# The conditioning product (56 blocks of w_ada times silu(c)): multiply and add on VectorE, sum over the partitions on TensorE

**Profiler page.** How to read it: one execution, slowest core, us unless ns; L and a number is a source line. 1 busy time by engine, 2 the same in 40 slices (tenths; PEclk the granted TensorE clock), 3 DMA queues, 4 the chain that set the end, 5 groups by cost and what they waited for, 6 DMA issues and landing times.

```text
span 3889.6 us, 47790 instructions
## 1 busy us (share of the span) xinstructions
PE 3337.7 (86%) x20372; PEld 2921.6 (75%) x20372; DVE 1956.3 (50%) x2620; ACT 1298.0 (33%) x1419; POOL 769.6 (20%) x311
## 2 busy tenths in 40 slices
PE   8898899999977699999968988798955778897887
PEld 6667499999966598999957878687843367886776
DVE  2232343333353543444554773536769934664476
ACT  0111133333422234443434344543420024343443
POOL 0000012222210112222211221011215411222122
PEclk9999899999988899999989998899977899998999
DMA  8443546565542445555533453143420233454342
GB/s 286 134 141 119 184 143 216 184 205 194 185 152 98 160 148 167 177 182 190 179 114 124 155 176 130 60 139 127 163 103 22 65 125 114 159 171 132 112 152 103
DMA packets 423093, 572.85 MB, mean 147 GB/s; under 512 B 9024, under 2 KB 363344, under 8 KB 422752
## 3 DMA queue, kind: packets, MB, share of 16 engines
q1 hardware_dynamic: 416928, 547.39, 42.6%
q0 software_dynamic: 5952, 22.39, 1.6%
HBM read 568.70 MB, written 1.05 MB: 146 GB/s over the span
## 4 chain that ended last, share of the span: by engine, by line
PE 62%; DVE 24%; ACT 7%; issue 5%; DMA 2%; POOL 1%; DVEq 0%; ACTq 0%; POOLq 0%
PE bank L482 14%; PE bank L483 14%; PE bank L484 14%; PE bank L485 13%; DVE ARENA L1795 5%; DVE ARENA L1807 4%; DVE ARENA L1802 4%; PE bank L535 4%; DVE parts L1782 4%; ACT parts L1282 3%; PE bank L490 2%; ACT ARENA L1290 1%; DVE X L1807 1%; DVE ARENA_R L1807 1%; ACT ARENA_R L1290 1%
## 5 line engine op out<-in xcount | busy, mean ns | idle before, releaser
L482 PE MATMUL bank<-ARENA_R,parts 128*128 128x256 f32 x4160 | 1191.7, 286 | 112.8 <-DVE parts L1782 39.2
L1074 POOL TENSOR_TENSOR parts<-ring,parts 128x2048 fp32r<-128x2048 f32 x137 | 636.1, 4643 | 2776.0 <-ACT parts L1282 2776.0
L483 PE MATMUL bank<-ARENA_R,parts 128*128 128x256 f32 x4160 | 1180.6, 284 | 0.0
L484 PE MATMUL bank<-ARENA_R,parts 128*128 128x256 f32 x4160 | 1179.8, 284 | 0.0
L1782 DVE TENSOR_TENSOR parts<-ring,parts 128x2048 fp32r<-128x2048 f32 x275 | 674.2, 2457 | 854.0 <-ACT parts L1282 854.0
L1282 ACT CAST parts<-ring 128x2048 fp32r<-128x2048 f32 x412 | 778.8, 1900 | 360.5 <-PE bank L484 327.6
L482 PEld LDWEIGHTS bank<-ARENA_R,parts 128*128 128x128 f32 x4160 | 797.0, 192 | 134.5 <-DVE parts L1782 46.1
L483 PEld LDWEIGHTS bank<-ARENA_R,parts 128*128 128x128 f32 x4160 | 797.1, 192 | 1.8
L484 PEld LDWEIGHTS bank<-ARENA_R,parts 128*128 128x128 f32 x4160 | 796.5, 191 | 0.0
L482 PE MATMUL bank<-parts,ARENA_R 128*128 128x512 f32 x1216 | 486.7, 400 | 26.5 <-DVE ARENA_R L1807 11.2
L483 PE MATMUL bank<-parts,ARENA_R 128*128 128x512 f32 x1216 | 482.3, 397 | 0.0
(11 more groups left out here) (144 smaller groups left out, 2632.4 us busy)
## 6 DMA issues: line engine op xcount, KB each, us to landing
ring<-in_ffn_w_up SPq DMA_DIRECT2D x88, 1024.0 KB, 5.2
ring<-in_moe_w_gate SPq DMA_DIRECT2D x64, 1024.0 KB, 5.5
ring<-in_moe_w_up SPq DMA_DIRECT2D x64, 1024.0 KB, 5.4
ring<-in_moe_w_down SPq DMA_DIRECT2D x64, 1024.0 KB, 5.1
ring<-in_w_ada SPq DMA_DIRECT2D x56, 1024.0 KB, 5.3
ring<-in_ffn_w_down SPq DMA_DIRECT2D x44, 1024.0 KB, 5.0
ring<-in_xa_wkv SPq DMA_DIRECT2D x32, 1024.0 KB, 5.4
ring<-in_a_w_in SPq DMA_DIRECT2D x16, 1024.0 KB, 5.5
```

The source lines that it names most:

```text
L482: eng.matmul(o, l.hi, r.hi, start=start, stop=False)
L483: eng.matmul(o, l.hi, r.lo, start=False, stop=False)
L484: return eng.matmul(o, l.lo, r.hi, start=False, stop=stop)
L1074: eng.tensor_tensor(p[:, 1, 0:size], w, p[:, 0, 0:size].bitcast(F32), ALU.subtract) \
```

**Starting point.**

| what | before |
|---|---|
| time, median of 3 runs (lowest to highest) | 3890.64 us (3890.63 to 3891.31) |
| profiled execution, its own time | 3891.42 us |
| its span in the trace | 3889.6 us |
| TensorE busy | 3337.7 us (86%) |
| VectorE busy | 1956.3 us (50%) |
| ScalarE busy | 1298.0 us (33%) |
| GpSimd busy | 769.6 us (20%) |
| TensorE, the w_ada products (line 535) | 210.3 us busy, 896 matmul instructions |
| chain that ended last | TensorE 62%, VectorE 24%, ScalarE 7% |
| of it, the w_ada products | 4% |

**Reference program.**

```python
cond = jax.nn.silu(c) @ w_ada + b_ada
mods = cond[:, :n_layer_mod].reshape(B, DEPTH, 2, 3, D)
kv_mod = cond[:, n_layer_mod:].reshape(B, 2, D)
...
shift, scale, gate = mods[:, layer, 0, 0], mods[:, layer, 0, 1], 1.0 + mods[:, layer, 0, 2]
h = modulate(x, shift, scale)
...
x = layer_norm(DEEPNORM_ALPHA * x + gate[:, None, :] * y, ln_g[layer, 0], ln_b[layer, 0])
```

**Change tried.** VectorE now makes the products: for each of the eight 128-row slabs of a block it multiplies the 128 x 256 slab by that slab's column of silu(c), a scalar per partition, and adds it into one tile `ADA`. TensorE takes `ADA` when this is done: for a gate one matmul with a matrix of ones, for the others two matmuls with `ADA` as the stationary side and one column of ones, which give the two columns directly. The diagonal step goes away. The ones are loaded at the start, and a slot of the ring is freed by VectorE's products.

```diff
@@ before_is_read (new, used by the loading engine)
+        def before_is_read(u):
+
+            if u["key"][0] == "ada":
+                return vector.sem, vector.at("ada_products", *u["key"][1:])
+            return sums.sem, u["taken"]
...
-                        sp.wait_ge(sums.sem, before["taken"])
+                        sp.wait_ge(*before_is_read(before))
@@ TensorE
             def ada_step(v, h):
-                w = take(("ada", v, h), cols_of(A["w_ada"], v * D + h * 256, 256), False)
-                pe.wait_ge(scalar.sem, scalar.at("csil"))
+
+                take(("ada", v, h), cols_of(A["w_ada"], v * D + h * 256, 256), False)
+                pe.wait_ge(vector.sem, vector.at("ada_products", v, h))
                 b = next_bank("ada", v, h)
-                for k in range(KD):
-                    last = eng.matmul(banks[b][:, 0:256], CSIL[:, k:k + 1].broadcast_to([P, P]), w[:, k, :],
-                                      start=k == 0, stop=k == KD - 1)
+                if v < 12 and v % 3 == 2:
+                    pe.wait_ge(landed["ones"], 16)
+                    last = eng.matmul(banks[b][:, 0:256], const("ones"), ADA[:, :], start=True, stop=True)
+                else:
+                    pe.wait_ge(landed["ones"], 16)
+                    for j in range(2):
+                        last = eng.matmul(banks[b][:, j:j + 1], ADA[:, j * P:(j + 1) * P], const("ones", 1),
+                                          start=True, stop=True)
                 last.then_inc(sums.sem, sums.up("ada", v, h))
                 frees(b, vector, "ada", v, h)
-                taken()
@@ VectorE
             def ada_step(v, h):
                 low_ahead(("ada", v, h))
+                n = 0 if old is None else old.unit_at[("ada", v, h)]
+                w = ring[n % NSLOT][:, :].rearrange("p (k n) -> p k n", k=KD)
+                ve.wait_ge(slot_landed[n % NSLOT], 16 * (n // NSLOT + 1))
+                ve.wait_ge(scalar.sem, scalar.at("csil"))
+                tt(ADA[:, :], w[:, 0, :], CSIL[:, 0:1].broadcast_to([P, 256]), ALU.mult)
+                for k in range(1, KD):
+                    stt(ADA[:, :], w[:, k, :], CSIL[:, k:k + 1], ADA[:, :], ALU.mult, ALU.add,
+                        *(("ada_products", v, h) if k == KD - 1 else ()))
                 b = bank_of("ada", v, h)
                 ve.wait_ge(sums.sem, sums.at("ada", v, h))
                 if v < 12 and v % 3 == 2:
...
                 at = 8 * v + 2 * h
-                for j in range(2):
-                    stt(SCR[:, :], banks[b][:, j * P:(j + 1) * P], 1.0, ident, ALU.mult, ALU.mult,
-                        *(("ada", v, h) if j else ()), acc=MOD[:, at + j:at + j + 1])
                 one = 1.0 if v == 13 or (v < 12 and v % 3 == 1) else 0.0
-                stt(MOD[:, at:at + 2], MOD[:, at:at + 2], one, col("b_ada", at, 2), ALU.add, ALU.add)
+                stt(MOD[:, at:at + 2], banks[b][:, 0:2], one, col("b_ada", at, 2), ALU.add, ALU.add, "ada", v, h)
```

More of the change, by code:

```diff
@@ L69 @@
     NCOLS += _n
-CONSTS = [("ident", 128), ("dist0", 128), ("dist1", 256), ("causal", 128), ("later", 128), ("negone", 128),
-          ("ones", 128), ("past0", 256), ("past1", 128), ("count", 4 * T), ("prio16", 16), ("prio4", 4)]
+CONSTS = [("ident", 128), ("ones", 128), ("dist0", 128), ("dist1", 256), ("causal", 128), ("later", 128),
+          ("negone", 128), ("past0", 256), ("past1", 128), ("count", 4 * T), ("prio16", 16), ("prio4", 4)]
 CONST_AT = {}
@@ L200, in build @@
         STAT = sb("STAT", [P, 64])
-        SCR = sb("SCR", [P, P])
+        ADA = sb("ADA", [P, 256])
         with nc.sbuf_tensor("ARENA_R", [P, NARENA], F32R) as ARENA_R:
@@ L217, in build @@
         slot_landed = [sem(f"slot_landed{i}") for i in range(NSLOT)]
-        small_names = ["cols", "ident", "consts", "gate0", "gate1", "gate2", "gate3", "x", "wif", "wr", "br", "xT",
+        small_names = ["cols", "ident", "ones", "consts", "gate0", "gate1", "gate2", "gate3", "x", "wif", "wr", "br", "xT",
                        "mem", "par", "br5", "bi5", "cr5", "ci5", "out"]
@@ L448, in take @@
                 split_count[0] += split
-                new.units.append({"src": src, "m": m, "taken": 1})
+                new.units.append({"src": src, "m": m, "taken": 1, "key": key})
                 new.unit_at[key] = n
@@ L1098, in _ @@
             load("ident", ident, A["consts"][:, 0:P])
+            load("ones", const("ones"), A["consts"][:, P:2 * P])
             for v in (0, 1):
@@ L1102, in _ @@
             gp.wait_ge(sums.sem, sums.at("start_rest"))
-            load("consts", CONST[:, P:NCONST], A["consts"][:, P:NCONST])
+            load("consts", CONST[:, 2 * P:NCONST], A["consts"][:, 2 * P:NCONST])
             for g in range(4):
```

**Outcome.** Run time went up by 6.7%.

The kernel takes 4150.47 us after the change (median of 4 runs, 4145.85 to 4155.47) against 3890.74 us before (3890.63 to 3891.31): 1.0667 times as long, 95% interval 1.065 to 1.0684. That is 260 us more; 149 us were forecast (4040 us), and the time lies above the forecast range of 4000 to 4080 us. The profiled execution took 4155.47 us, its span is 4153.7 us.

The account below looks back on a forecast made before the run. TensorE was taken to bound most of the kernel. Losses of 57 and 12 us (experts), 50 (stage starts), 7 (start), 8 (projection) and 17 (heads) summed to 151 us, giving 4040 us, range 4000 to 4080 us.

Parts of the forecast that it names:

- the three stage starts: Ahead of both expert stages and the attention: four hand-overs behind VectorE's normalisation instead of TensorE computing under it, 17 us each, 50 us.
- VectorE comes late, and the order of its list is why: In an expert, VectorE makes a low part awaiting ScalarE's rounding before the products; TensorE can't pass: 4.8 us, twelve times, 57 us.
- the experts': Twelve experts with one block each: 57 us for late hand-overs and 12 us for the clock, 69 us in all.
- those of the start, the input projection and the mLSTM heads: Hand-overs outside the experts and attention: 7 us at the start, 8 us in the projection, 17 us in four heads.
- the term for one hand-over: Each block goes serially from VectorE to TensorE and back, about 4.7 us, of which eight product passes take 3.6 us.
- the term for the clock: In the twelve experts, TensorE's idle stretch may lower the granted clock: 1 us each, 12 us.
- the attention loop as nothing: In the attention loop the times of TensorE and VectorE cancel, so the change costs 0 us there.
- The strongest way to the other side: VectorE's products run ahead under TensorE's matmuls: 24 expert and head blocks gain some 3 us each, about 3820 us; no chance given.

**Why the forecast had the direction right and the size wrong.**

**The main cause of the slowdown.** The kernel got 260 us slower (3890.7 to 4150.5 us), for the greater part because VectorE's instruction list reaches the products of a w_ada block only after TensorE has finished everything ahead of that block, so that the products, which TensorE used to make itself, now run while TensorE stands still, and its clock falls in the wait. In one expert with a block TensorE stood still for 8.4 us, where before it computed the block in about 3.5 us, and then needed 15.0 us for matmuls that took 13.2 us. With nothing changed but the place of the products in the twelve experts, moved to where TensorE still has work, the kernel took 4018.1 us: 132 us came back, and these experts ran 33 us faster than before the change (409.07 against 442.39 us), though the products themselves took 8.3 us there in place of 4.1. So neither VectorE's speed at the products nor the way over a second engine makes it slow there; the place does. This is shown for the experts, which lost 98 us, and for the three stage starts with four blocks (below), which lost 82 us. At the start of the kernel, where no other work stands ahead of the blocks, a block took 5.5 us in place of TensorE's 3.7.

**Right: VectorE comes late, and the order of its list is why.** The forecast said that VectorE makes a low part, which waits for ScalarE's rounding, ahead of the products, and that TensorE can't pass the block. The trace after the change shows just this order, and with the low parts behind the products the kernel took 4085.6 us, 65 us less than with them ahead.

**Right: the three stage starts lose what was hidden under the normalisation.** Each held four blocks that TensorE computed while VectorE normalised rows. With the products of two of the four moved ahead of the normalisation the kernel took 4102.9 us, 48 us less.

**Where the forecast fell short.** It added up to 151 us; the traces differ by 264 us. Of the some 112 us between, 29 are the experts' (98 in place of 69), 31 the three stage starts' (82 in place of 51), 29 those of the start, the input projection and the mLSTM heads (61 in place of 32), 11 the attention's, and some 12 stand where no block is computed and are probably scatter. The mechanism was right; the terms below were too small, and one wait was missing.

**Wrong: the term for one hand-over.** The forecast took 4.7 us for a block that goes from VectorE to TensorE and back. Eight passes of products took 4.1 us in place of 3.6 (each of the last seven starts 0.52 us after the one before, not 0.45), and the way over TensorE 1.1 to 1.4 us, behind the start of the kernel nearly always with the granted clock at half; it took 0.76 us in the one block that came right behind a busy stretch, with the clock at 1.00. Blocks in a row took 5.5 to 6.0 us each. In an expert TensorE went on 5.9 us late (9.4 us from its last matmul to its next in place of 3.5), where 4.8 us were forecast: 71 us in place of 57. At the start eight blocks cost 13.5 us more in place of 7 (the forecast's own 8 x 4.7 less 29.7 is 7.9), and the projection and the heads together 47.5 us in place of 25. In the projection, four blocks in a row that end in a gate took 5.9 us each (96.69 to 120.31 in the trace). These three stages were compared in the traces and not varied.

**Wrong: the term for the clock.** The forecast gave 1 us an expert. The 67 matmuls behind the wait took 13.2 us before, and 15.0 or 16.0 us after the change, in turn: 1.8 or 2.8 us lost, 27 us in the twelve in place of 12. When TensorE ran matmuls of constants during the wait, the wait stayed; in four experts the granted clock then stayed at 1.00 and the same matmuls took 13.3 us, in eight it was at half for 3.4 us and they took 14.9 us. The kernel took 4128.5 us, 22 us less. The Trainium skill, page "TensorE: Matmul & The Clock Gate", section "HAM oscillation — how this bites in real kernels", tells of a kernel in which a wait between bursts of matmuls lets the clock fall each time, so that every burst begins cold; the matmuls of 0.43 us behind the wait and 0.23 us later show the same here.

**Wrong: a wait that the forecast missed.** A stage start was priced at 17 us; the three cost 25.5, 31.5 and 24.5 us. The change frees a ring slot by VectorE's products. The next weights are loaded into that slot, ScalarE rounds them, and VectorE makes their low part before it turns to the next block, so one wait of 5.6 to 6.2 us for a load stands among the four blocks of each start. The forecast gave this part of the change no price. Where the products stood ahead of the normalisation, or the low parts behind the blocks, this wait was gone. In two of the three starts a GpSimd instruction also made the products of one block 4 us longer, which the forecast didn't have either.

**Wrong: the attention loop as nothing.** It cost 13.6 us (the whole attention stage 11.5 us, since the projections ahead of the loop took 2 us less). TensorE's 4.6 us and VectorE's end of 0.9 us gave way to a hand-over of 5.4 us, which also begins later, since VectorE first ends the values of the pair before: a step that took 13.6 us took 14.5 us. Two steps made a low part of 2.3 us ahead of the products, which TensorE's matmuls had covered before, and took 18.0 us, and in one step the products took 4.1 us longer beside a GpSimd instruction.

**The strongest way to the other side** was that products under TensorE's matmuls gain some 3 us a block. As the change was made, none of the 24 blocks of the experts and heads had this. With the products moved in the experts the gain came, 2.75 us a block (37.8 to 35.05 us).

**What stays open.** The moved products and the two early blocks at the stage starts gave back 132 and 48 us in separate kernels; they were not run together. Of the rest, some 61 us in the start, the projection and the heads, the split between the longer hand-over and the half clock was not tested. Why the clock fell in eight of the twelve experts although TensorE ran constants in the wait isn't shown.

**What to carry to other kernels.**

When work moves from the engine that sets the time to one that is half idle, look at where it lands in the second engine's list, not at its share of busy time: it must stand where that engine waits and the first one still has work. Then follow what each side waits for just ahead of it (here a low part, and through the ring slot a load), and count the clock: a wait that didn't exist before costs its own length and a slow stretch behind it.

**What the runs showed of the hardware that was not expected.**

A VectorE product ran about 4 us longer when a GpSimd subtraction of 128 x 2048 elements ran at the same time. VectorE's and GpSimd's timelines after the change, at the start of the first experts:

```profile
546.11 7.72 DVE L1819 SCALAR_TENSOR_TENSOR ADA<-ring,CSIL,ADA 128x256 f32<-128x256 f32 x7
```

```profile
546.32 4.62 POOL L1085 TENSOR_TENSOR parts<-ring,parts 128x2048 fp32r<-128x2048 f32 x1 [460.89 <-ACT parts L1294]
```

Seven products that take 3.61 us elsewhere took 7.72 us, and the longest single one 4.60 us against a median of 0.485 us. It began at 546.63, after the GpSimd instruction, and ended at 551.23, 0.28 us after it; the product that had begun before the GpSimd instruction took its usual 0.48 us. In the traces of the changed kernel and the four experiments all 29 products that began during such a subtraction ended 0.28 to 0.29 us after it, and all 21 that had begun before one took at most 0.49 us. After the change this hit three blocks, about 12 us in all. The Trainium skill, page "SBUF — State Buffer", section "Who interferes with whom", says that a VectorE instruction with two inputs in SBUF contends with a GpSimd instruction that reads SBUF, that the shared pair of ports is an exclusive lock, and that issue order decides who blocks; these rows agree.
